# The first FFN's first three steps on unsplit fp32 weights, with the norm's root applied behind the products

## The edit

Steps 0 to 2 multiply the fp32 weights as they landed (`land`) with fp32 chunks `raw0` = x times g times the scale, which ScalarE makes chunk by chunk as each modulation block comes in; the products carry no root. Step 0 goes chunk by chunk, with the matmuls for the sum of squares in between. VectorE then multiplies each step's products by the root (`rs`) into `gu`, and ScalarE and VectorE go on from there. The affine products `h` for step 3 are made later by VectorE, from `raw0` and `rs`. Pairs 2, 3 and 4 are loaded only after the step that reads their landing buffer, pair 2 now ahead of the shift's blocks, and `x` ahead of the scale's. The shift's products with the weights of steps 0 to 2 have 48 equal columns instead of one (`WIDE`), and step 3 goes chunk by chunk over both blocks (`up_first`).

```diff
...
 RAW = (2, 3, 5)
-SHIFT0 = {1: [(1, k) for k in range(4)], 2: [(1, k) for k in range(4, KD)]}
+SHIFT0 = {2: [(1, k) for k in range(KD)]}
+WIDE = 48
 _ab = iter([(6, k) for k in range(4, KD)] + [(7, k) for k in range(KD)])
...
         raw_both = proj[:, 8:17, :].rearrange("p c s -> p (c s)")[:, 0:KD * (S + 2)].bitcast(BF16).rearrange("p (b k s) -> p b k s", b=2, s=S + 2)
+        raw0 = proj[:, 8:8 + KD, :]
         raw_hi, raw_lo, raw_shift = raw_both[:, 0, :, 0:S], raw_both[:, 1, :, 0:S], raw_both[:, :, :, S]
...
         bias_out, raw_scaled = sem("bias_out"), sem("raw_scaled")
-        plain_hi_ready, plain_ready, shift0_ready = sem("plain_hi_ready"), sem("plain_ready"), sem("shift0_ready")
+        plain_ready, shift0_ready = sem("plain_ready"), sem("shift0_ready")
         bias0_mm, bias0_out = sem("bias0_mm"), sem("bias0_out")
+        base0_set, ada0_set, raw0_scaled = sem("base0_set"), sem("ada0_set"), sem("raw0_scaled")
         out_saved = sem("out_saved")
...
                     sp.wait_ge(lo_ready, PAIR_SPLIT[t - LAND])
+                if LAND <= t < LAND + UNSHIFTED:
+                    sp.wait_ge(gu_ready, t - LAND + 1)
                 w = D if half(t) else 2 * D
...
             load_pair(0)
-            for k in range(2):
-                load_mod(0, k)
+            sp.dma_start(par_s[:, 0:PAR_FIRST], par[:, 0:PAR_FIRST]).then_inc(par_in, 16)
             sp.dma_start(x[:], xT).then_inc(x_in, 16)
-            sp.dma_start(par_s[:, 0:PAR_FIRST], par[:, 0:PAR_FIRST]).then_inc(par_in, 16)
-            for k in range(2, KD):
+            for k in range(KD):
                 load_mod(0, k)
             load_pair(1)
-            for k in range(4):
+            load_pair(2)
+            for k in range(KD):
                 load_mod(1, k)
-            load_pair(2)
             load_down(0)
-            for k in range(4, KD):
-                load_mod(1, k)
             for i, (kind, blocks) in enumerate(STAGES):
...
                         for k in range(KD):
-                            if i == 0 and j == UNSHIFTED and b == 0:
-                                pe.wait_ge(h_ready, k + 1)
                             m = product(pw[j % (LAG + 1)][:, b * S:(b + 1) * S], weights(t0 + j, b, k, slice(0, P)), hidden(k),
...
                     m.then_inc(gu_ready, 1)
+                def plain_product(j, b, k):
+
+                    return mm(pw[j][:, b * S:(b + 1) * S], land[:, j % LAND, b, k * P:(k + 1) * P], raw0[:, k, :],
+                              start=(b == 0 and k == 0), stop=(k == KD - 1), skip_group_check=True)
+
+                def up_plain_first():
+
+                    pe.wait_ge(land_load[0], 16)
+                    for k in range(KD):
+                        pe.wait_ge(plain_ready, k + 1)
+                        for b in range(2):
+                            m = plain_product(0, b, k)
+                        if k == KD - 1:
+                            m.then_inc(gu_ready, 1)
+                        pe.wait_ge(sq_ready, k + 1)
+                        m = mm(pssq[:, 0:S], ones[:], sq[:, k, :], start=(k == 0), stop=(k == KD - 1))
+                    m.then_inc(ssq_ready, 1)
+
                 def up_plain(j):
+                    pe.wait_ge(land_load[j % LAND], 16 * (j // LAND + 1))
                     for b in range(2):
-                        await_triple(t0 + j, b + 1)
                         for k in range(KD):
-                            if j == b == 0:
-                                pe.wait_ge(plain_ready, k + 1)
-                            m = product(pw[j][:, b * S:(b + 1) * S], weights(t0 + j, b, k, slice(0, P)), [raw_hi[:, k, :], raw_lo[:, k, :]],
-                                        start=(b == 0 and k == 0), stop=(k == KD - 1))
+                            m = plain_product(j, b, k)
                     m.then_inc(gu_ready, 1)
                 def shift0_products(j):
                     pe.wait_ge(shift0_ready, 1)
+                    pe.wait_ge(root_ready, ROOT["norm", 0])
                     for b in range(2):
...
                             o = 2 * j + b
-                            m = product(pssq[:, S + o:S + o + 1] if j == 0 else acc[:, 1536 + o:1537 + o], weights(t0 + j, b, k, slice(0, P)), [shift0[:, 0, k:k + 1], shift0[:, 1, k:k + 1]],
+                            at = pssq[:, S + o * WIDE:S + (o + 1) * WIDE] if j == 0 else acc[:, 1536 + o * WIDE:1536 + (o + 1) * WIDE]
+                            m = product(at, weights(t0 + j, b, k, slice(0, P)), [shift0[:, h, k:k + 1].to_broadcast([P, WIDE]) for h in range(2)],
                                         start=(j < 2 and b == 0 and k == 0), stop=(k == KD - 1))
...
                     if i == 0 and j < UNSHIFTED:
-                        up_plain(j)
+                        if j:
+                            up_plain(j)
+                        else:
+                            up_plain_first()
                         if j == UNSHIFTED - 1:
...
                         up_raw(j)
-                    elif i and j == (2 if i in RAW else 0):
-                        if f0:
-                            pe.wait_ge(act_ready, f0)
+                    elif j == (2 if i in RAW else UNSHIFTED if i == 0 else 0):
+                        if f0 + j > LAG:
+                            pe.wait_ge(act_ready, f0 if i else j - LAG)
                         up_first(j)
...
             pe.wait_ge(ones_set, 1)
-            sumsq(0)
             for i, (kind, blocks) in enumerate(STAGES):
...
             def norm_plain():
+                act.wait_ge(base0_set, 1)
                 for k in range(KD):
-                    act.wait_ge(affine_ready, k + 1)
-                    fn(raw_hi[:, k, :], h[:, k, :], ACT.Copy).then_inc(plain_hi_ready, 1)
-                split_high(BEGIN[2:])
+                    act.wait_ge(mod_used, k + 1)
+                    fn(ada[:, 0, k:k + 1], macc[:, 0, k:k + 1], ACT.Identity, scale=pa("ng1", k), bias=ada[:, 1, k:k + 1]).then_inc(ada0_set, 1)
+                    act.wait_ge(ada0_set, k + 1)
+                    fn(raw0[:, k, :], x[:, k, :], ACT.Copy, scale=ada[:, 0, k:k + 1]).then_inc(plain_ready, 1)
+                split_high(BEGIN[2:4])
+                root_table()
+                root_of(0)
+                split_high(BEGIN[4:])
                 warm(ACT.Silu)
...
             def hidden_plain(ks):
                 for k in ks:
+                    act.wait_ge(affine_ready, k + 1)
                     fn(h_hi[:, k, :], h[:, k, :], ACT.Identity, bias=modT[:, 1, k:k + 1]).then_inc(h_hi_ready, 1)
             def norm(n):
...
             def silu(f, j):
...
                 if i == 0 and j < UNSHIFTED:
-                    act.wait_ge(gu_ready, j + 1)
+                    act.wait_ge(raw0_scaled, j + 1)
                     act.wait_ge(bias0_out, min(j, 1) + 1)
-                    fn(sig[:, j % 2, :], pw[j][:, 0:S], ACT.Silu, bias=bias0[:, 2 * j:2 * j + 1]).then_inc(silu_done, 1)
+                    fn(sig[:, j % 2, :], sig[:, j % 2, :], ACT.Silu, bias=bias0[:, 2 * j:2 * j + 1]).then_inc(silu_done, 1)
                 elif i in RAW and j < 2:
...
             squares(0)
-            root_table()
-            root_of(0)
             def pair_exp(i, kind, p):
...
             def norm_plain():
-                dve.wait_ge(mod_done, 1)
-                done(v.scalar_tensor_tensor(ada[:, 0, :], modT[:, 0, :], 1.0, pa("ng1", 0, KD), ALU.add, ALU.mult))
-                dve.wait_ge(root_ready, ROOT["norm", 0])
-                for k in range(KD + 2):
-                    if k < KD:
-                        v.scalar_tensor_tensor(h[:, k, :], x[:, k, :], ada[:, 0, k:k + 1], rs[:], ALU.mult, ALU.mult).then_inc(affine_ready, 1)
-                    if k >= 2:
-                        dve.wait_ge(plain_hi_ready, k - 1)
-                        v.tensor_tensor(raw_lo[:, k - 2, :], h[:, k - 2, :], raw_hi[:, k - 2, :], ALU.subtract).then_inc(plain_ready, 1)
                 split_low(BEGIN[2:4])
-                for g, k in SHIFT0[1]:
+                for g, k in SHIFT0[2][0:4]:
                     mod_block(g, k)
                 split_low(BEGIN[4:6])
-                for g, k in SHIFT0[2]:
+                for g, k in SHIFT0[2][4:]:
                     mod_block(g, k)
...
                 v.tensor_tensor(shift0[:, 1, :], modT[:, 1, :], shift0[:, 0, :], ALU.subtract).then_inc(shift0_ready, 1)
+            def affine_plain(k):
+
+                v.tensor_tensor(h[:, k, :], raw0[:, k, :], rs[:], ALU.mult).then_inc(affine_ready, 1)
+
             def hidden_plain(ks):
                 for k in ks:
+                    if k + 5 < KD:
+                        affine_plain(k + 5)
                     dve.wait_ge(h_hi_ready, k + 1)
...
                 def gated_plain(j):
+                    dve.wait_ge(gu_ready, j + 1)
+                    dve.wait_ge(root_ready, ROOT["norm", 0])
+                    v.tensor_tensor(gu[:, j % 2], pw[j][:].rearrange("p (b s) -> p b s", b=2),
```

(18 more changed lines are left out.)

## The computation

```python
cond = jax.nn.silu(c)
m = (cond @ w_mod[l] + b_mod[l]).reshape(bsz, 3, 3, D_MODEL)
x = x + 0.5 * m[:, 0, 2][:, None] * swiglu(adaln_in(x, norm_g[l, 0], m, 0),
                                           ffn_w1[l, 0], ffn_w3[l, 0], ffn_w2[l, 0])
...
def adaln_in(x, g, m, i):
    return rmsnorm(x, g) * (1 + m[:, i, 1][:, None]) + m[:, i, 0][:, None]

def swiglu(h, w1, w3, w2):
    return (jax.nn.silu(h @ w1) * (h @ w3)) @ w2
```

## Baseline

| | |
|---|---|
| median of 3 runs | 1842.34 us (1841.74 to 2084.3) |
| profiled execution, its time and its span | 1842.52 us, 1840.7 us |
| PE, DVE, ACT busy | 98%, 76%, 53% of the span |
| chain that ended last, by engine | PE 86%, DVE 9%, ACT 3%, issue 1%, DMA 1% |
| granted TensorE clock, mean | 0.994 |
| DMA in the 3rd and 4th of 40 slices (46 us each) | 376 and 414 GB/s |
| in the first 20 us: PE, DVE, ACT busy | 5.70, 10.10, 9.19 us |
| from 20 to 40 us: PE, DVE, ACT busy | 15.59, 19.33, 9.71 us |
| from 50 us on, in each 10 us to 110: PE busy | 10.00 us |

### One profiled run, no edit

The page is one execution under the profiler, slowest core; times in us unless marked ns, Lnnn a source line. Parts: engine busy times, 40 slices in busy tenths (PEclk is TensorE's granted clock), DMA queues, the critical chain, the costliest instruction groups (busy, mean ns, idle before and its releaser), DMA issues.

```text
span 1840.7 us, 38752 instructions
## 1 busy us (share of the span) xinstructions
PE 1801.1 (98%) x16384; PEld 1572.0 (85%) x16384; DVE 1400.6 (76%) x2255; ACT 983.2 (53%) x1637; POOL 6.6 (0%) x15
## 2 busy tenths in 40 slices
PE   5999999999999999999999999999999999999998
PEld 4888788878888877888888888888888888778887
DVE  7898789998899877776676667877667666778664
ACT  4645566544654456464464446565446444576443
POOL 0000000000000000000000000000000000000000
PEclk9999999999999999999999999999999999999999
DMA  9899664998599833476756665357565665526661
GB/s 358 328 376 414 219 224 166 354 335 286 180 384 380 338 134 119 157 263 229 241 180 219 199 202 175 116 195 234 202 207 173 227 199 202 170 85 218 206 207 47
DMA packets 84808, 420.88 MB, mean 229 GB/s; under 512 B 9347, under 2 KB 9523, under 8 KB 57851
## 3 DMA queue, kind: packets, MB, share of 16 engines
q1 hardware_dynamic: 82700, 410.46, 63.0%
q0 software_dynamic: 1936, 7.95, 1.2%
HBM read 417.24 MB, written 1.13 MB: 227 GB/s over the span
## 4 chain that ended last, share of the span: by engine, by line
PE 86%; DVE 9%; ACT 3%; issue 1%; DMA 1%; SPq 0%; DVEq 0%; ACTq 0%
PE pw L569 18%; PE pw L571 18%; PE pw L570 18%; PE acc L569 9%; PE acc L571 9%; PE acc L570 9%; DVE ring_lo L1892 3%; DVE modw L1748 1%; PE acc L853 1%; PE acc L871 1%; DMA biasT<-wmod 1%; PE pw L829 1%; ACT ring_hi L1370 1%; PE pssq L638 1%; PE acc L851 0%
## 5 line engine op out<-in xcount | busy, mean ns | idle before, releaser
L569 PE MATMUL pw<-h_hi,ring_hi 128*128 128x256 bf16 x3048 | 831.9, 273 | 3.2 <-DVE biasT L2134 1.7
L570 PE MATMUL pw<-h_lo,ring_hi 128*128 128x256 bf16 x3048 | 831.5, 273 | 0.0
L571 PE MATMUL pw<-h_hi,ring_lo 128*128 128x256 bf16 x3048 | 831.5, 273 | 0.0
L1892 DVE TENSOR_TENSOR ring_lo<-land,ring_hi 128x1024 bf16<-128x1024 f32 x418 | 493.7, 1219 | 44.4 <-ACT ring_hi L1370 43.9
L1370 ACT ACTIVATE ring_hi<-land 128x1024 bf16<-128x1024 f32 x418 | 417.8, 1043 | 42.1 <-PE pw L571 16.0
L569 PE MATMUL acc<-a_hi,ring_hi 128*128 128x256 bf16 x1376 | 376.1, 273 | 0.0
L571 PE MATMUL acc<-a_hi,ring_lo 128*128 128x256 bf16 x1376 | 376.1, 273 | 0.0
L570 PE MATMUL acc<-a_lo,ring_hi 128*128 128x256 bf16 x1376 | 376.1, 273 | 0.0
L569 PEld LDWEIGHTS pw<-h_hi,ring_hi 128*128 128x128 bf16 x3048 | 298.4, 98 | 52.1 <-issue 10.0
L570 PEld LDWEIGHTS pw<-h_lo,ring_hi 128*128 128x128 bf16 x3048 | 298.5, 98 | 35.3 <-issue 0.3
L571 PEld LDWEIGHTS pw<-h_hi,ring_lo 128*128 128x128 bf16 x3048 | 298.5, 98 | 34.9
(11 more groups left out here) (344 smaller groups left out, 1742.8 us busy)
## 6 DMA issues: line engine op xcount, KB each, us to landing
land<-stream SPq DMA_DIRECT2D x207, 1024.0 KB, 5.2
land_d<-stream SPq DMA_DIRECT2D x209, 512.0 KB, 3.6
modw<-wmod SPq DMA_DIRECT2D x130, 512.0 KB, 6.8
biasT<-wmod SPq DMA_DIRECT2D x14, 512.0 KB, 12.2
biasT<-bias_rows POOLq DMA_DIRECT2D x3, 1536.0 KB, 10.4
biasT<-bias_rows POOLq DMA_DIRECT2D x1, 3072.0 KB, 18.1
land<-stream SPq DMA_DIRECT2D x4, 512.0 KB, 4.7
cst_s<-cst SPq DMA_DIRECT2D x1, 1792.0 KB, 11.7
```

Of the source, the lines that this page charges most:

```text
L569: mm(o, lhs[0], rhs[0], start=start, stop=False, skip_group_check=True)
L570: mm(o, lhs[0], rhs[1], start=False, stop=False, skip_group_check=True)
L571: return mm(o, lhs[1], rhs[0], start=False, stop=stop, skip_group_check=True)
L1892: v.tensor_tensor(ring_lo[:, t % RING, b, :], land[:, t % LAND, b, :] if b < 2 else land_d[:, DOWN_NO[t] % LAND, :], ring_hi[:, t % RING, ...
```

## Timing with the edit

Change in run time: +0.41%.

The changed kernel took 1848.73 us (median of 5, 1848.36 to 1852.22) against 1841.83 before: a ratio of 1.0041, interval 1.0029 to 1.0052. By the medians it is 6.9 us slower. The ratio compares fast executions alone, without the 2084.3 us of one execution of the kernel before.

What follows compares the result with a forecast made beforehand. The prediction took VectorE to feed TensorE, so that step 3's start sets the time. Its terms, -1.0 + 2.7 + 0.8 + 0.5 = +3.0 us, gave 1845 us, range 1839 to 1850.

Steps and rivals of the forecast that it cites:

- -1.0 for an earlier shift: Modulation shift on VectorE: ready near 42.3 us, 1 us earlier than before the change, entered as -1.0 us.
- +3.5 for more work between the shift and step 3: Between shift and step 3: +2.7 us for VectorE's added work and +0.8 for needing the second half of the split.
- +0.5 for a slow clock: Ahead of step 3: TensorE idles, then may run at clock 0.50; an allowance of +0.5 us.
- the shift is ready near 42.3, 1 us earlier: VectorE's shift: fourth block lands near 33.7, then a split of 2.3 us and four blocks of 1.15 us each.
- Step 0 was to end near 24: TensorE's step 0: without the root wait it follows the modulation blocks, ending near 24 us instead of 31.
- the shift's fourth block was to land 9.7 us behind pair 2's issue: Loads issued after step 0: at 410 GB/s the shift's fourth block lands near 33.7 us.
- +2.7 us for VectorE's root scaling and affine products: VectorE ahead of triple 3: 3.9 us of added work, about 1.2 of it in former waits, so +2.7 us.
- +0.8 for step 3 needing both halves of a split: Start of step 3: it alternates both weight blocks chunk by chunk, so needs the split's second half too, +0.8 us.
- step 3 waits for VectorE: Start of step 3: VectorE must first finish the shift (43.14), eight low halves (47.38) and split of triple 3 (50.73).
- TensorE's unshifted steps lead to the modulation blocks at 31.26: Chain before the change: waits hand the path from TensorE's unshifted steps to VectorE's modulation blocks at 31.26 us.
- The fp32 steps: TensorE's two steps after step 0: slower fp32 products take 14 to 16 us, to about 39, off the path.

## Looking back

### Why the prediction was right in direction and under half the size

**What cost the time.** The main cause of the 6.9 us is the new load order: the eight modulation blocks of the shift are issued behind weight pair 2, and pair 2 may only be issued once step 0 has read its landing buffer. The engine that issues DMA stood at that wait until 27.48 us in the profiled execution, the DMA engines fell idle from about 22 to 28 us, and VectorE idled 7.28 us for the first block. With only the old order of these loads put back (the shift's first four blocks ahead of pair 2, the other four behind it), the kernel took 1843.11 us, 0.9 us over the 1842.18 of the kernel before on the same chip, where the changed kernel is 6.9 us over.

**The forecast's sign was in part luck.** I forecast +3.0 us: -1.0 for an earlier shift, +3.5 for more work between the shift and step 3, +0.5 for a slow clock. The largest part of what was measured, 4.15 us, is the late shift, which I had put down as a gain; the sign came out right through the other terms, and the stated range of 1839 to 1850 us was wide enough to hold the error.

**The step that failed: "the shift is ready near 42.3, 1 us earlier".** It was ready near 47.5, 4.15 us later than before. The mechanism, blocks behind pair 2 behind step 0, was seen; two terms were too small. Step 0 was to end near 24, and pair 2 went out at 27.48: its matmul instructions took 0.43 us each until about 20 us (four in 1.71 us) and 0.215 after that (four in 0.86), while its chunks came every 1.28 us, and the lag was never made up. With TensorE kept busy from the start by extra matmuls, pair 2 went out at 25.47. And the shift's fourth block was to land 9.7 us behind pair 2's issue (24 to 33.7); VectorE took it up on landing 11.3 us behind it (27.48 to 38.77). The DMA engines moved 205 GB/s from 28 to 30 us and about 410 after that, by 38.77 some 4.0 MB (an estimate from these windows), while pair 2 and four blocks are 3.1 MB, so that later blocks took part of the flow; how much the slow restart costs and how much this sharing, no run separates. That is 3.5 and 1.6 us, together the 5 us between forecast and measurement.

**The work behind the shift: near in sum, not in reason.** I put +2.7 us for VectorE's root scaling and affine products and +0.8 for step 3 needing both halves of a split; the time from the shift to step 3 grew by 3.05 us. Both terms start from the reading that in the kernel before step 3 waits for VectorE. Its chain and its windows of PE say otherwise:

```profile
28.90 2.36 DVE ring_lo L1892 x2
...
47.26 0.23 PE acc L569
...
51.76 0.11 PE acc L569
```

```profile
49.00:50.00 1.00, 1.00 (x6) 0.50 0.00 0
```

From the shift (43.14) to step 3 (52.09) that chain lies on TensorE: the shift's products, then the down product of step 0, most of it at clock 0.50. VectorE's first half of the split ended at about 51.9, just in time. After the change the down product ran at 1.00 and TensorE waited 2.9 us for VectorE, so the path changed engines, and the 3.05 us are no plain sum of added work. (Nor do TensorE's unshifted steps lead to the modulation blocks at 31.26, as I read it: the row ahead of them is VectorE's split at 28.90.) With the added work taken out from behind the shift, the kernel took 1850.04 us, no less: TensorE's own shift products, at the half clock after a wait of 6.3 us, ended as late, and VectorE had to wait for them. It is not one engine's cost.

**The clock: +0.5.** In the profiled execution step 3 ran 5.5 us at clock 0.50, 2.7 us lost. That is most of why this execution took 1852.22 us and not 1848.73; with the pause ahead of step 3 filled by extra matmuls the clock stayed at 1.00 there and the median at 1848.95. By that run the medians hold next to nothing of it.

**The fp32 steps: right.** Two steps were to take 14 to 16 us and took 14.2 (27.4 to 41.6), off the path, as TensorE then waited 5.9 us for the shift.

**The sum.** 4.15 us for the late shift and 3.05 behind it, less 0.3 for products done early, are 6.9 us in the profiled execution, as much as between the medians. The shares vary from one execution to the next: in the run with the pause filled the shift was ready at 45.9 and step 3 started at 58.5. With the old load order the shift is 1.1 us earlier than before the change, the size that I had forecast for the new order, 2.2 us more go behind it, and 0.9 us of loss are left, which the interval (0.9995 to 1.0014) does not tell from nothing. What these 0.9 us consist of is open: with VectorE's added work moved ahead of the shift as well, the kernel took 1844.4 us, as in its profiled execution that work delayed the blocks by as much as it saved behind them (1.1 us each) and step 3 ran at the half clock for 2.3 us.

### What to carry to other kernels

A DMA that waits for compute holds up every transfer issued behind it on the same engine: put transfers that need no wait ahead of it, or the path stands while the DMA engines do. Finishing a first step sooner gains nothing if the next wait (here the shift) is fed by something the change moved back; follow that wait to its DMA. Before moving work off a path, look for a second chain beside it that ends just as late, and for real idle room where the work is put. Before pricing work added to one engine, read in the chain which engine releases the next step: here it was not the one that I added work to.

### What the runs showed of the hardware that was not expected

In the changed kernel TensorE's fp32 instructions with 256 columns started 0.43 us apart in the first six microseconds of its work (14 to 20 us) and 0.215 us apart afterwards, though the recorded granted clock stood at 1.00 throughout; with 44 extra matmuls run ahead of them there were 11 from 16 to 18 us instead of 6. The Trainium skill, "TensorE: Matmul & The Clock Gate" (section "What's actually happening"), says that the throttled clock is the default and that activity releases it; the halved pace agrees with that. The same page of the Trainium skill, in its section "Seeing it yourself", warns that recorded clock events can't be fully trusted, and the 1.00 beside a halved pace agrees too.

A pause did not always bring the half clock: after 2.7 us without work step 3 ran at 1.00 (the changed kernel with the old load order), after 2.2 us at 0.50 (with VectorE's affine products made early as well), after 2.9 us at 0.50 (the changed kernel). After 2.0 us (the affine products made early, without the old load order) it began at 1.00 and fell to 0.50 at about 59.8 us, one microsecond into unbroken work. A gain that rests on avoiding one such pause has to be timed several times.
